# Dilated attention with queries on partitions and a true row maximum, groups combined through DRAM, and three buffers in the state space

## The edit

Attention is turned round: queries lie on partitions. The mask is a table of 0 and -1e30 that a matmul with the identity puts into the score banks ahead of the scores. VectorE takes each row's maximum, ScalarE exponentiates with the negated maximum as its bias, one instruction per head; TensorE transposes the probabilities, VectorE copies them out, and the product with [v, 1] gives numerator and row sum together. Results of groups 0 and 1 with their maxima go to DRAM (`att`, 264 floats per token and group); when group 2 comes to the same tokens they are read back, and the three groups are combined block by block on VectorE and ScalarE, then transposed into `attn_fm`. The rotation of q and k moves from VectorE to GpSimd. The score banks and the projection banks become single. The norm of the first sequence runs beside its first 16 blocks, with four x buffers, and uses Ln and Exp in place of Sqrt and a reciprocal. The last four blocks' results are transposed beside the projections of u. In the state space `tab` and `mats` have three buffers. Some semaphores are shared.

```diff
-        xst = [at(f"xst{i}", 78 + 4 * i, D, F32) for i in range(2)]
+        xst = [at(f"xst{i}", kb, D, F32) for i, kb in enumerate((78, 82, 130, 134))]
...
-        acc = at("acc", 24, 4 * S, F32)
+        prob = [at(f"prob{i}", 33.25 + 2 * i, 1024) for i in range(2)]
+        probT = [at(f"probT{i}", 45.25 + 2 * i, 1024) for i in range(2)]
+        ob = [at(f"ob{i}", 49.25 + 1.0625 * i, 264, F32) for i in range(4)]
+        ag = [at(f"ag{i}", 59 + 3.125 * i, 3 * 264, F32) for i in range(4)]
...
-        tab = [[at(f"tab{j}{k}", 40 + 8 * j + 4 * k, 1024, F32) for k in range(2)] for j in range(2)]
+        tab = [[at(f"tab{j}{k}", kb + 4 * k, 1024, F32) for k in range(2)] for j, kb in enumerate((40, 48, 78))]
-        mats = [at(f"mats{i}", 90 + 5 * i, 2560) for i in range(2)]
+        mats = [at(f"mats{i}", kb, 2560) for i, kb in enumerate((90, 95, 130))]
...
         def act_a(e, n):
-            e.activation(out=rs[n % 2][:, 0:1], in_=ss[n % 2][:, 0:1], func=AF.Sqrt, scale=1.0 / D, bias=eps[:, 0:1]).then_inc(sg["a_root"], 1)
+            e.activation(out=ss[n % 2][:, 0:1], in_=ss[n % 2][:, 0:1], func=AF.Ln, scale=1.0 / D, bias=eps[:, 0:1]).then_inc(sg["a_squared"], 1)
+            e.activation(out=rs[n % 2][:, 0:1], in_=ss[n % 2][:, 0:1], func=AF.Exp, scale=-0.5).then_inc(sg["a_root"], 1)
...
-        pbanks = [(banks[0], banks[1]), (banks[6], banks[7])]
-        bT, bSc, bV = banks[2], [banks[3], banks[4]], banks[5]
+        bQK, bAux, bV, bT, bS2, bPT, bO65 = banks[0], banks[1], banks[2], banks[3], [banks[4], banks[5]], banks[6], banks[7]
...
             def proj(ix):
-                if ix >= 2:
-                    e.wait_ge(sg["b_evac"], n - 1)
+                e.wait_ge(sg["a_evac"], 16 * q + min(ix + 1, 16))
+                if ix >= 1:
+                    e.wait_ge(sg["b_qk"], n)
                 for kc in range(8):
-                    e.matmul(bA[:, 0:384], lhsT=hblk[:, kc, :], rhs=W3[:, kc, 0:384], start=kc == 0, stop=kc == 7)
+                    e.matmul(bQK[:, :], lhsT=hblk[:, kc, :], rhs=W3[:, kc, 0:512], start=kc == 0, stop=kc == 7)
+                if ix >= 1:
+                    e.wait_ge(sg["b_evac"], n)
                 for kc in range(8):
-                    ins = e.matmul(bB[:, 0:384], lhsT=hblk[:, kc, :], rhs=W3[:, kc, 384:768], start=kc == 0, stop=kc == 7)
+                    ins = e.matmul(bV[:, 0:256], lhsT=hblk[:, kc, :], rhs=W3[:, kc, 512:768], start=kc == 0, stop=kc == 7)
...
             def scores(ix):
+                lo = 0 if BLOCKS[ix][3] > 0 else 128
+                for par in range(2):
+                    e.matmul(bS2[par][:, :].rearrange("p (j k) -> p j k", j=2)[:, :, lo:256], lhsT=identb[:],
+                             rhs=smask[:].rearrange("p (j k) -> p j k", j=2)[:, :, lo:256], start=True, stop=False)
+                for h in range(4):
+                    if BLOCKS[ix][3] > 0:
+                        e.matmul(bS2[h % 2][:, o_:o_ + 128], lhsT=lhs, rhs=kprev[pb:pb + 64, ks], start=False, stop=False)
+                    ins = e.matmul(bS2[h % 2][:, o_ + 128:o_ + 256], lhsT=lhs, rhs=kcur[pb:pb + 64, ks], start=False, stop=h >= 2)
...
+            def pt(ix):
+                for h in range(4):
+                    for half in ((0, 1) if BLOCKS[ix][3] > 0 else (1,)):
+                        ins = e.transpose(bfv(bPT)[:, c_:c_ + 128], prob[ix % 2][:, c_:c_ + 128], identb[:])
...
             for ix in range(NBLK):
+                if q == 0 and ix + 4 < 16:
+                    pe_a(e, ix + 4)
                 scores(ix)
                 if ix + 1 < NBLK:
                     transp(ix + 1)
                 if ix >= 1:
-                    pv(ix - 1)
+                    pt(ix - 1)
+                if ix - 4 >= G2:
+                    attn_tr(e, q, ix - 4)
                 if ix + 3 < NBLK:
                     proj(ix + 3)
+                if ix >= 1:
+                    pv(ix - 1)
...
             for ix in range(NBLK):                          # act_b
                 softmax(ix)
+                if ix - 3 >= G2:
+                    weights(e, q, ix - 3)
                 if ix + 3 < NBLK:
                     evac(ix + 3)
+                if ix - 4 >= G2:
+                    attn_copy(e, q, ix - 4)
+                if ix >= 1:
+                    o_copy(ix - 1)
+                if q == 0 and ix + 6 < 16:
+                    act_a(e, ix + 6)
...
+            for ix in range(NBLK):                          # dve_b
+                maxima(ix)
+                if ix + 1 < NBLK:
+                    qkcopy(ix + 1)
+                if ix >= 1:
+                    ptcopy(ix - 1)
+                if q == 0 and ix + 4 < 16:
+                    dve_a_evac(e, ix + 4)
+                if q == 0 and ix + 5 < 16:
+                    dve_a(e, ix + 5)
+                if ix - 2 >= G2:
+                    differ(ix - 2)
+                if ix - 3 >= G2:
+                    combine(ix - 3)
-            e.reciprocal(out=acc[:, 2 * S:4 * S], in_=acc[:, 2 * S:4 * S]).then_inc(sg["b_recip"], 1)
-            e.tensor_tensor(out=attn_fm[:], in0=acc[:, 0:2 * S], in1=acc[:, 2 * S:4 * S], op=ALU.mult).then_inc(sg["b_attn"], 1)
...
+        def sp_b(e, q):
+            for ix in range(G2):
+                e.wait_ge(sg["b_o"], N0 + ix + 1)
+                e.dma_start(out=att_rows(q, BLOCKS[ix][0], ix), in_=ob[ix % 4][:]).then_inc(sg[f"ob{ix % 4}_out"], 16)
+            for ix in range(G2, NBLK):
+                for g in range(2):
+                    e.dma_start(out=ag[ix % 4][:, g * 264:(g + 1) * 264], in_=att_rows(q, g, ix)).then_inc(sg[f"ag{ix % 4}_in"], 16)
...
         def sp_c(e, q):
             for o in range(8):
-                if o >= 2:
-                    e.wait_ge(sg["c_p1"], n - 1)
-                    e.wait_ge(sg["c_p2"], n - 1)
+                if o >= 3:
+                    e.wait_ge(sg["c_p1"], n - 2)
+                    e.wait_ge(sg["c_p2"], n - 2)
                 for k in range(2):
-                    e.dma_start(out=tab[o % 2][k][:], in_=ssm_tab[k, :, o * 1024:(o + 1) * 1024]).then_inc(sg[f"tabs{o % 2}_in"], 16)
-                if o >= 2:
-                    e.wait_ge(sg["c_y"], 2 * (n - 1))
-                e.dma_start(out=mats[o % 2][:], in_=ssm_mats[o]).then_inc(sg[f"mats{o % 2}_in"], 16)
+                    e.dma_start(out=tab[o % 3][k][:], in_=ssm_tab[k, :, o * 1024:(o + 1) * 1024]).then_inc(sg[f"tabs{o % 3}_in"], 16)
+                if o >= 3:
+                    e.wait_ge(sg["c_y"], 2 * (n - 2))
+                e.dma_start(out=mats[o % 3][:], in_=ssm_mats[o]).then_inc(sg[f"mats{o % 3}_in"], 16)
```

More of the change, by code:

```diff
@@ L485, in build_program @@
         W3s = [w_[:].rearrange("p (k c) -> p k c", k=8) for w_ in wqs]
-        acc = at("acc", 24, 4 * S, F32)
[L487 to L495, removed]
+        vaug = [at(f"vaug{i}", 24 + 0.53125 * i, 260) for i in range(6)]
+        qktm = [at(f"qktm{i}", 27.25 + i, 512) for i in range(3)]
+        qkT = [at(f"qkT{i}", 30.25 + i, 512) for i in range(3)]
+        prob = [at(f"prob{i}", 33.25 + 2 * i, 1024) for i in range(2)]
+        probT = [at(f"probT{i}", 45.25 + 2 * i, 1024) for i in range(2)]
+        ob = [at(f"ob{i}", 49.25 + 1.0625 * i, 264, F32) for i in range(4)]
+        q8 = [at(f"q8{i}", 53.5 + 0.5 * i, 128, F32) for i in range(3)]
+        rp = [[at(f"rp{i}_{k}", 55 + 0.5 * (2 * i + k), 128, F32) for k in range(2)] for i in range(3)]
+        smask = at("smask", 58, 512)
+        ag = [at(f"ag{i}", 59 + 3.125 * i, 3 * 264, F32) for i in range(4)]
+        prod = at("prod", 71.5, 768, F32)
+        attm = [at(f"attm{i}", 74.5 + 0.5 * i, 256) for i in range(2)]
+        nb = [at(f"nb{i}", 75.5 + 0.0625 * i, 4, F32) for i in range(2)]
+        cm = at("cm", 75.625, 4, F32)
+        cd = [at(f"cd{i}", 75.6875 + 0.0625 * i, 12, F32) for i in range(2)]
+        cl = at("cl", 75.8125, 12, F32)
+        cden = at("cden", 75.875, 4, F32)
         wus = at("wus", 78, 8 * 512)
@@ L563, in dve_a @@
             e.wait_ge(sg["a_root"], n + 1)
-            e.reciprocal(out=rs[p][:, 0:1], in_=rs[p][:, 0:1]).then_inc(sg["a_recip"], 1)
-            e.wait_ge(sg["a_recip"], n + 1)
             if n >= 2:
                 e.wait_ge(sg["a_tr"], n - 1)
-            e.scalar_tensor_tensor(out=htm[p][:], in0=xst[p][:], scalar=rs[p][:, 0:1], in1=gain0[:], op0=ALU.mult, op1=ALU.mult).then_inc(sg["a_normed"], 1)
+            e.scalar_tensor_tensor(out=htm[p][:], in0=xst[n % 4][:], scalar=rs[p][:, 0:1], in1=gain0[:], op0=ALU.mult, op1=ALU.mult).then_inc(sg["a_normed"], 1)
         def a_bank(n):
-            return banks[6 + n % 2] if n < 16 else banks[7]
+            return banks[1] if n < 16 else banks[7]
         def pe_a(e, n):
             e.wait_ge(sg["a_normed"], n + 1)
-            if n >= 16:
+            if n >= 1:
                 e.wait_ge(sg["a_evac"], n)
-            elif n >= 2:
-                e.wait_ge(sg["a_evac"], n - 1)
             for kc in range(8):
@@ L586, in dve_a_evac @@
```

(234 more changed lines are left out.)

224 lines of the change are left out of this document (88 added, 136 removed).

## What the kernel has to compute

```python
h = rmsnorm(x, norm_mix_g)                     # x: (16, 2048, 1024)
proj = h @ w_in                                # q, k, v of 12 heads x 64; u: 512; two gates x 1024
q, k = partial_rope(q, pos), partial_rope(k, pos)
for (window, dilation) in ((128, 1), (512, 4), (2048, 16)):      # 4 heads in each group
    # positions t, t - d, t - 2d, ... form subsequences; blocks of 128 queries see
    # the block before (banded) and their own block (causal)
    s = q_blk @ [k_prev, k_blk].T / 8          # masked with -1e30
    m = max(s); p = exp(s - m); l = sum(p)
    o = p @ [v_prev, v_blk] / l;  lse = m + log(l)
attn = sum over groups of softmax(lse over groups) * o           # (16, 2048, 256)
ssm  = s5_branch(u)                            # diagonal complex scan, GELU, gated product
merged = gate0 * (attn @ w_attn_out) + gate1 * ssm
x = x + merged @ w_out
x = x + (silu(h2 @ w_gate) * (h2 @ w_up)) @ w_down               # h2 = rmsnorm(x)
out = rmsnorm(x)
```

## Baseline

| | before |
|---|---|
| median of 3 runs | 2630.53 us (2624.22 to 2637.29) |
| profiled execution, its own time | 2639.23 us |
| its span on the slowest core (core 6) | 2637.7 us |
| busy on that core: TensorE / VectorE / ScalarE / GpSimd | 2004.0 / 1128.0 / 815.1 / 350.6 us |
| span of the eight cores | 2614.4 to 2637.7 us |
| attention, first sequence: first projection to start of the reciprocal | 310.5 to 529.3 us |
| attention, second sequence: reciprocal starts | 1236.9 us |

### One profiled run, no edit

One profiled execution on the slowest core, in us unless ns is written; L12 is line 12 of the kernel. 1 busy time (PEld: TensorE's weight loads), 2 busy tenths in 40 slices (PEclk: granted clock), 3 DMA queues, 4 the chain that ended last, 5 costly groups with the idle time before them and its releaser, 6 DMA issues.

```text
span 2637.7 us, 34194 instructions; the slowest of 8 cores (2614.4 to 2637.7 us)
## 1 busy us (share of the span) xinstructions
PE 2004.0 (76%) x11654; PEld 1073.6 (41%) x11795; DVE 1128.0 (43%) x1740; ACT 815.1 (31%) x1828; POOL 350.6 (13%) x258
## 2 busy tenths in 40 slices
PE   0201399862289995998424899889999999999998
PEld 0100266641144443676322344344444444444444
DVE  6763345763435552457544345322223232222222
ACT  2442254421124442543111234122323242232321
POOL 0001044313310003442234000400000000000000
PEclk9999999975599997999656999999999999999999
DMA  2038600022183349000223723992021111202101
GB/s 41 1 161 189 126 2 2 1 72 84 52 124 107 102 114 162 2 2 2 91 90 78 144 81 95 157 171 80 17 80 49 48 65 40 88 17 80 46 35 49
DMA packets 112217, 194.33 MB, mean 74 GB/s; under 512 B 15920, under 2 KB 73648, under 8 KB 111024
## 3 DMA queue, kind: packets, MB, share of 16 engines
q1 hardware_dynamic: 48336, 145.46, 16.0%
q0 software_dynamic: 63712, 46.67, 13.5%
HBM read 191.58 MB, written 47.19 MB: 91 GB/s over the span
## 4 chain that ended last, share of the span: by engine, by line
PE 62%; DMA 9%; DVE 9%; POOL 4%; issue 4%; ACT 3%; SPq 0%; another core or an unknown queue 0%; DVEq 0%; ACTq 0%; POOLq 0%
PE bank L1386 11%; PE bank L1365 11%; PE bank L1370 11%; PE bank L614 4%; PE bank L612 4%; PE bank L1063 3%; PE bank L1068 3%; DMA xst<-x 3%; DMA mats<-ssm_mats 3%; PE bank L1111 3%; DMA dpw<-wao 2%; DVE zz L991 2%; POOL P L854 2%; DVE acc L775 2%; PE bank L1088 2%
## 5 line engine op out<-in xcount | busy, mean ns | idle before, releaser
L1365 PE MATMUL bank<-h2fm,wgu 128*128 128x512 bf16 x1382 | 329.9, 379 | 2.5 <-DVE x1s L1171 1.2
L1370 PE MATMUL bank<-h2fm,wgu 128*128 128x512 bf16 x1378 | 329.9, 379 | 1.6
L1386 PE MATMUL bank<-wd,actb 128*128 128x512 bf16 x1376 | 305.3, 380 | 1.7
L1343 DVE TENSOR_TENSOR actb<-silu,bank 128x512 bf16<-128x512 f32 x176 | 121.1, 688 | 426.0 <-PE bank L1370 408.7
L1305 ACT ACTIVATE silu<-bank 128x512 f32<-128x512 f32 x176 | 105.1, 597 | 407.1 <-PE bank L1365 406.9
L1365 PEld LDWEIGHTS bank<-h2fm,wgu 128*128 128x128 bf16 x1408 | 137.7, 98 | 167.5 <-issue 1.6
L1370 PEld LDWEIGHTS bank<-h2fm,wgu 128*128 128x128 bf16 x1408 | 137.8, 98 | 166.1
L1386 PEld LDWEIGHTS bank<-wd,actb 128*128 128x128 bf16 x1408 | 136.9, 98 | 160.3 <-issue 1.4
L904 PE MATMUL bank<-mats,U 128*128 128x128 bf16 x128 | 39.2, 307 | 172.6 <-POOL P L854 172.6
L580 PE MATMUL bank<-identb,htm 128*128 128x128 bf16 x256 | 27.1, 271 | 180.3 <-DVE htm L568 158.1
L612 PE MATMUL bank<-wg,h_fm 128*128 128x384 bf16 x768 | 145.1, 333 | 2.2 <-DVE h_fm L586 2.2
(11 more groups left out here) (239 smaller groups left out, 3223.7 us busy)
## 6 DMA issues: line engine op xcount, KB each, us to landing
xst<-x SPq DMA_DIRECT2D x32, 512.0 KB, 7.9
tab<-ssm_tab SPq DMA_DIRECT2D x32, 512.0 KB, 5.0
xsd<-x SPq DMA_DIRECT2D x32, 512.0 KB, 5.3
x1buf<-x1s SPq DMA_DIRECT2D x32, 512.0 KB, 3.6
xf<-x1buf SPq DMA_DIRECT2D x32, 512.0 KB, 4.3
xr<-x1buf SPq DMA_DIRECT2D x32, 512.0 KB, 3.5
out<-xr SPq DMA_DIRECT2D x32, 512.0 KB, 2.6
mats<-ssm_mats SPq DMA_DIRECT2D x16, 640.0 KB, 5.2
```

The lines of the kernel that those rows point to most:

```text
L1343: e.tensor_tensor(out=AC3[:, c, :], in0=silu[m % 2][:], in1=banks[2 + m % 2][:, :], op=ALU.mult).then_inc(sg["f_act"], 1)
L1365: ins = e.matmul(banks[m % 2][:, :], lhsT=W[:, kc, cs], rhs=H2[:, kc, :], start=kc == 0, stop=kc == 7)
L1370: ins = e.matmul(banks[2 + m % 2][:, :], lhsT=W[:, 8 + kc, cs], rhs=H2[:, kc, :], start=kc == 0, stop=kc == 7)
L1386: ins = e.matmul(bF[k % 3][:, :], lhsT=AC3[:, c, i * 128:(i + 1) * 128], rhs=WDF[c][:, half * 512:(half + 1) * 512], start=c == 0, stop=c ...
```

## Expected

It took normalisation alone in front, attention nearly all on TensorE, and the matrices' load on every state-space chunk as the bounds; -11 +33 -14 -62 -20 = -74 gave 2557, predicted as 2565 us, range 2485 to 2645.

## On the chip

New time over old: 0.9879, so faster.

Over ten runs of each, the changed kernel took 2610.82 us (2599.94 to 2893.01) and the kernel before 2637.55 us (2624.22 to 2851.74); the ratio is 0.9879, 95% interval 0.9851 to 0.9908, 1.2% faster or about 32 us. In some executions the cores of one die (half of the chip) ran at a lower granted clock: the two medians hold them, while the ratio, the changed kernel's 2599.94 to 2619.52 us in its six other runs and all times of the experiments leave them out. The profiled execution took 2600.88 us; its slowest core (core 1) spanned 2598.4 us.

What follows compares the result with a forecast made beforehand.

Steps and rivals of the forecast that it cites:

- The wait before the second attention: Before the second attention: four x buffers hide part of the 14.69 us wait; with the shorter start, -20 us.
- The second attention: Second sequence's attention: blocks lengthen from 4.55 to an estimated 5.2 us, 250 us in all, +33 us.
- the first with its earlier start: First attention: 16 blocks carrying normalisation take 6 us each, but attention starts some 65 us earlier, -11 us.
- one pace of 5.2 us: Attention blocks: single score banks chain scores, maxima and exponentials, about 4.8 us; with added TensorE and VectorE work, 5.2 us.
- The state space: State space: third buffer takes the matrices' 5 us load off six or seven chunks' path per sequence, about -62 us.
- The gap behind attention: Behind attention: the 25.77 us reciprocal falls away; with projections of u beside it, -7 us per sequence, -14 us.
- The 8 us held back for gathers: Whole kernel: allowance for stalls when gathering groups from DRAM, raising the summed 2557 us to the predicted 2565 us.
- The slower outcome that was considered: Attention: the four engines' waits don't overlap, 96 blocks take 6.5 us, +125 us, about 2685 us; chance of slower 0.16.

## Afterwards

### Why the prediction had the direction and missed the size

Forecast were 2565 us, 2.5% faster; measured 1.2%. **The main cause of the outcome:** the third buffers of the state space save 54 us (149.9 and 148.6 us became 122.4 and 122.5; with two buffers put back, 154.0 and 147.9), while the start of attention, 64 us earlier, is eaten up by 95 us of longer attention (215.4 and 216.5 us became 270.3 and 256.8). That leaves 31 us of loss there; 9 us won at the start of the state space and 5.5 us elsewhere make up the net 37 us on the cores' medians.

The forecast added up to -74 us, twice as much. Of the 37 us that are missing, 18 belong to the wait before the second attention, 9 to the two attentions, 8 to the state space and 5 to the gap behind attention; 3.5 us came in that no term had.

- **The wait before the second attention, forecast -20, measured -2: the step that failed most.** Four x buffers were to hide a load of x. The term was even larger than the 14.69 us of the wait that was named (a second one, of 9.34 us, followed it in the kernel before). But SyncE's queue issues the load of each of the last tiles only behind the store of a finished tile of the first sequence, which waits for the merge; a free buffer does not move it forward. Issues of the changed kernel, 935 to 985 us:

```profile
944.71 0.33 SPq L1209 DMA_DIRECT2D x1buf<-x1s  x1
...
945.60 0.38 SPq L549 DMA_DIRECT2D xst<-x  x1
959.88 0.33 SPq L1209 DMA_DIRECT2D x1buf<-x1s  x1
960.30 0.38 SPq L549 DMA_DIRECT2D xst<-x  x1
```

  The kernel before has the same order (965 to 1030 us):

```profile
982.24 0.33 SPq L1046 DMA_DIRECT2D x1buf<-x1s  x1
...
983.13 0.44 SPq L547 DMA_DIRECT2D xst<-x  x1
```

  This is read from the program's order and these rows; no run moved the load.
- **The second attention, forecast +33, measured +40; the first with its earlier start, forecast -11, measured -9: sums near, in part by luck, and the mechanism wrong.** I had one pace of 5.2 us set by a chain of scores, maxima and exponentials behind single score banks. That chain binds no group as a whole: group 1, and group 0 of the second sequence, run at 4.5 to 4.6 us, close to TensorE's own time (39.43 of 40.00 us busy in group 0). Only the mean of the second sequence's three groups, 5.0 us, is near 5.2. Nor does -11 follow from the forecast's own paces: 16 blocks of 6 us and 32 of 5.2 make 262 us, 43 above its 219, so with a start 65 us earlier it had to be -22. The surplus sits where engines wait for one another in their program orders. Beside the norm a block takes 5.88 us, because a tile's transposes stand ahead of the scores on TensorE and wait for VectorE, which waits for the scores: with these transposes moved behind the scores, 4.99 us. In the last group two loops of nearly equal length hold 5.9 us: VectorE's combining (ten instructions a block, where I had counted nine), and transposes, projection and ScalarE's copies in turn. With the combining cut to one product it still took 5.1 to 5.2 us; with the combined block's transposes put behind the projection as well, 3.92 us.
- **The state space, forecast -62, measured -54: right, 8 us short.** The matrices' load stood on every chunk's chain. Incomplete was the reason that the matrices' buffer alone frees them: with three for the matrices and two for the tables the stage still took 149.3 and 145.4 us, since one queue issues tables and matrices in turn and the tables wait for products of the chunk two back. TensorE's granted clock in the stage, a mixture of its two levels, was 0.55 before and 0.61 after (580 to 690 us), and with two buffers put back 0.53 there and 0.63 in the second sequence (1290 to 1390 us), though the stage was long in both; so neither the clock nor the missing reciprocal explains it.
- **The gap behind attention, forecast -14, measured -9.** The reciprocal of 25.77 us is gone, but it had run beside the projections of u. In its place these projections wait four times for ScalarE, which copies a combined block into `attn_fm` before it empties the projection's bank. Chain of waits of the changed kernel, 503 to 565 us:

```profile
526.64 1.26 ACT attn_fm L621
527.90 0.43 ACT Y L1096
...
528.47 1.94 PE bank L1023 x8
```

  Four such copies are about 5 us, an estimate from these rows; no run took them out.
- **The 8 us held back for gathers** were not lost there: with the gathers kept, the combining cut and the transposes moved, the last group ran at 3.92 us.
- **The slower outcome that was considered,** in which the engines' waits do not overlap and every block takes 6.5 us, did not come about; only half of the 96 blocks, those of the norm and of the combining, came near it (5.9 us).

The Trainium skill, "PSUM — Partial Sum Buffer", section "Engine vs sequencer instructions", says that the queues of ScalarE, VectorE and GpSimd are strictly first in, first out and that matmuls start in program order. The trace agrees: in the loops of 6.3 and 5.66 us an engine with work at hand waits behind an older instruction, and both opened when the order was changed (the second with the combining cut).

What was not tried: the full combining with the late transposes, and the three reorderings together.

### What to carry to other kernels

Before a buffer is credited with hiding a load, follow the issuing queue: what stands ahead of that load in program order, and what does that wait for? Loads that alternate on one queue can need their extra buffer together: here the stage took 149.3 us with the third buffer for one of them and 122.4 us with it for both. For a pipeline over several engines, list the loops that pass through two engines' program orders, not only each engine's sum; a loop of nearly the same length behind the first one takes away much of what cutting the first would bring (here 5.9 us a block became 5.1, and 3.92 only with the second loop opened).

### What the runs showed of the hardware

ScalarE's copy of 256 columns into `attn_fm`, every 16th token, took 1270 ns, while its copy of 256 columns into `vaug`, in runs of 64, took 395 ns in the same stretch of the changed kernel (1160 to 1220 us). The Trainium skill, "SBUF — State Buffer", in the note on SBUF cachelines of its section "Door 1: The DMA port swizzle", says that an access that crosses into a new 16-byte line pays a penalty. The two durations agree, but no run here changes the stride alone (the source's type differs too).

Ln and Exp of the norm, beside the exponentials of attention, caused no table load between 225 and 560 us on the slowest core. The Trainium skill, "ScalarE: Activation LUTs", section "Table sets: the hidden batching unit", lists one set that holds both; the trace agrees.
